# Another order of the weight loads in the attention mixer of a two-layer diffusion backbone

**Profile.** One profiled execution on the slowest core, in us unless ns is written; L12 is line 12 of the kernel. 1 busy time (PEld: TensorE's weight loads), 2 busy tenths in 40 slices (PEclk: granted clock), 3 DMA queues, 4 the chain that ended last, 5 costly groups with the idle time before them and its releaser, 6 DMA issues.

```text
span 1889.0 us, 23199 instructions
## 1 busy us (share of the span) xinstructions
PE 1826.8 (97%) x8928; PEld 1465.4 (78%) x8928; DVE 1325.6 (70%) x1268; ACT 996.3 (53%) x887; POOL 69.3 (4%) x65
## 2 busy tenths in 40 slices
PE   7999899999999999879999999999999999999997
PEld 2677787888888778577888888888888888888886
DVE  3654834544544557548889888888888888888887
ACT  2422323312222243536777777677777777777774
POOL 2100311000000020020000000000000000000000
PEclk9999999999999999888999999999999999999999
DMA  9454256322222363526989889989989999889894
GB/s 360 170 189 156 92 195 226 112 89 99 81 92 109 112 237 134 223 74 247 357 334 360 346 340 355 353 340 348 349 344 349 337 354 356 337 350 351 339 354 153
DMA packets 68567, 477.09 MB, mean 253 GB/s; under 512 B 7531, under 2 KB 9036, under 8 KB 11548
## 3 DMA queue, kind: packets, MB, share of 16 engines
q1 hardware_dynamic: 66176, 469.79, 65.5%
q0 software_dynamic: 1264, 4.20, 0.7%
q10 hardware_dynamic: 1068, 2.29, 0.4%
HBM read 475.20 MB, written 1.05 MB: 252 GB/s over the span
## 4 chain that ended last, share of the span: by engine, by line
PE 93%; DVE 2%; DMA 2%; POOL 1%; ACT 1%; issue 1%; SPq 0%; DVEq 0%; POOLq 0%; ACTq 0%
PE ps L1022 11%; PE ps L1024 11%; PE ps L1023 11%; PE ps L517 11%; PE ps L519 10%; PE ps L518 10%; PE ps L1052 6%; PE ps L1054 6%; PE ps L1053 6%; PE ps L535 2%; PE ps L990 2%; PE ps L1040 1%; DMA raw<-w_ada 1%; POOL ssum L2002 1%; PE ps L574 1%
## 5 line engine op out<-in xcount | busy, mean ns | idle before, releaser
L1454 DVE TENSOR_TENSOR wlo<-raw,whi 128x2048 fp32r<-128x2048 f32 x397 | 903.3, 2289 | 185.0 <-ACT whi L1103 184.0
L1103 ACT ACTIVATE whi<-raw 128x2048 fp32r<-128x2048 f32 x397 | 755.1, 1917 | 221.7 <-PE ps L1024 98.9
L1022 PE MATMUL ps<-whi,ghi 128*128 128x512 f32 x896 | 359.3, 401 | 1.6 <-DVE glo L1926 1.6
L1024 PE MATMUL ps<-whi,glo 128*128 128x512 f32 x896 | 354.3, 395 | 0.0
L1023 PE MATMUL ps<-wlo,ghi 128*128 128x512 f32 x896 | 354.0, 395 | 0.0
L517 PE MATMUL ps<-hhi,whi 128*128 128x512 f32 (+1 forms) x784 | 289.1, 369 | 4.9 <-DVE hlo L1531 3.3
L519 PE MATMUL ps<-hhi,wlo 128*128 128x512 f32 (+1 forms) x784 | 285.8, 365 | 0.0
L518 PE MATMUL ps<-hlo,whi 128*128 128x512 f32 (+1 forms) x784 | 285.8, 364 | 0.0
L1024 PEld LDWEIGHTS ps<-whi,glo 128*128 128x128 f32 x896 | 169.2, 189 | 39.7
L1022 PEld LDWEIGHTS ps<-whi,ghi 128*128 128x128 f32 x896 | 169.4, 189 | 38.1 <-issue 1.8
L1023 PEld LDWEIGHTS ps<-wlo,ghi 128*128 128x128 f32 x896 | 169.4, 189 | 35.6
(11 more groups left out here) (278 smaller groups left out, 1694.7 us busy)
## 6 DMA issues: line engine op xcount, KB each, us to landing
raw<-w_moe SPq DMA_DIRECT2D x337, 1024.0 KB, 5.5
raw<-w_ffn SPq DMA_DIRECT2D x33, 1024.0 KB, 5.0
raw<-w_ada SPq DMA_DIRECT2D x24, 1024.0 KB, 5.9
raw<-w_oda SPq DMA_DIRECT2D x24, 1024.0 KB, 5.9
raw<-w_in SPq DMA_DIRECT2D x10, 1024.0 KB, 7.2
raw<-w_oin SPq DMA_DIRECT2D x9, 1024.0 KB, 6.3
raw<-w_out SPq DMA_DIRECT2D x4, 1024.0 KB, 4.8
raw<-w_oout SPq DMA_DIRECT2D x4, 1024.0 KB, 4.8
```

Of the source, the lines that this page charges most:

```text
L1022: mm(ps[bank][:], ghi[:, k], w[0], start=(k == 0), stop=False)
L1024: m = mm(ps[bank][:], glo[:, k], w[0], start=False, stop=(k == KT - 1))
L1103: return nc.scalar.activation(dst, src, ACT.Copy, scale=scale)
L1454: vv.tensor_tensor(wlo[:, at % SPLIT], raw[:, slot], whi[:, at % SPLIT].bitcast(F32), ALU.subtract).then_inc(raw_free[slot], 1)
```

**Old kernel.**

| | before |
|---|---|
| time, median of 3 runs (lowest, highest) | 1893.07 us (1890.76, 1894.17) |
| profiled execution: time, span | 1890.93 us, 1889.0 us |
| TensorE matmul (PE) busy | 1826.8 us, 97% |
| VectorE (DVE), ScalarE (ACT) busy | 1325.6 us (70%), 996.3 us (53%) |
| chain that ended last | PE 93%, DVE 2%, DMA 2% |
| mean split of a block, ScalarE L1103 / VectorE L1454 | 1917 ns / 2289 ns |
| first expert matmul (L1022) | 858.9 us after the start of the span |

**Computes.**

```python
def odd_layer(x, ctx, mod_x, mod_c, ...):
    sh1, sc1, g1, sh2, sc2, g2 = mod_x          # silu(c) @ o_ada_w + o_ada_b, six parts
    hc = modulate(ctx, norm1, csh1, csc1)       # context keys and values only
    p = modulate(x, norm1, sh1, sc1) @ w_in
    q, k, v, s = jnp.split(p, [...], axis=-1)
    y_att = window_attention(q, k, v, kc, vc, sink)       # 8 heads, 2 blocks of 128 queries
    y_sc = short_gated_conv_mix(s, sc_conv)
    x = x + g1 * (jnp.concatenate([y_att, y_sc], axis=-1) @ w_out)
    x = x + g2 * moe_swiglu(modulate(x, norm2, sh2, sc2), router_w, router_b, moe_wg, moe_wu, moe_wd)
```

**Patch.** The list of loads is reordered behind the last input block: output blocks 0 and 1, then all eight modulation blocks, then output blocks 2 and 3. Before, it was two modulation blocks, output block 0, two modulation blocks, output blocks 1 and 2, four modulation blocks, output block 3. The order in which TensorE uses the blocks stays. ScalarE and VectorE split output block 2 behind `attended(1)` and `attended_lo(1)`, not before the last heads, and one `through("oin", 7)` of VectorE comes two steps later.

```diff
@@ _sequence
     seq += [("oin", 0), ("oin", 1)] + [("oda", i) for i in range(UNIT, 2 * UNIT)]
-    seq += [("oin", b) for b in range(2, OWIN)]
-    for b in range(2):
-        seq += [("oda", 2 * UNIT + 2 * b), ("oda", 2 * UNIT + 2 * b + 1), ("oout", b)]
-    seq += [("oout", 2)] + [("oda", i) for i in range(2 * UNIT + 4, 3 * UNIT)] + [("oout", 3)]
+    seq += [("oin", b) for b in range(2, OWIN)] + [("oout", 0), ("oout", 1)]
+    seq += [("oda", i) for i in range(2 * UNIT, 3 * UNIT)] + [("oout", 2), ("oout", 3)]
     return seq
@@ ScalarE
             attended(0)
-            through("oout", 2)
             exponentials(3)
             odd_rows(2)
             copy_transposed(2)
             copy_transposed(3)
             attended(1)
+            through("oout", 2)
             for j in range(OWOUT):
@@ VectorE
-            through("oin", 7)
             local_scores(0, 0)
             qk_turn(2)
+            through("oin", 7)
             gated(10)
```

**Forecast.** The prediction took TensorE's chain in the second layer's mixer, waiting for modulation blocks behind output blocks in the load queue, to set the pace. 1893.1 less 3.9 gave 1889.2 us, range 1886.8 to 1891.8.

**Outcome.** About level: a run takes 0.29% less time than it did.

| | before | changed |
|---|---|---|
| time, median of 8 runs each | 1890.70 us | 1885.63 us |
| lowest, highest | 1888.63, 1894.17 us | 1884.55, 1887.30 us |
| ratio, changed to before | | 0.9971 (95%: 0.9960 to 0.9982) |
| span of the profiled execution | 1889.0 us | 1884.0 us |
| TensorE matmul busy | 1826.8 us | 1825.6 us |

The change makes the kernel 5.1 us faster by the medians, 5.5 us by the ratio, about 0.3%. The runs of before went on beside those of the changed kernel, so that their median is now 1890.70 us and not the 1893.07 us of the first three.

The account below looks back on a forecast made before the run.

Parts of the forecast that it names:

- the load order: Second layer's mixer, modulation blocks: three blocks left to fetch instead of five, TensorE goes on 3.2 to 4.5 us earlier.
- TensorE's clock: At the last modulation block: matmuls of 0.9 to 1.9 us; in the slower case clock and transfers take the gain back.
- the sum: Whole kernel: 1893.1 less 3.9 gives 1889.2 us; all that follows the modulation blocks moves along.
- the third output block's splits: Behind the last heads: 1.9 us of ScalarE and 2.3 of VectorE, ending near 813.2, hidden by 1.6 us.
- later start: Load queue at the modulation blocks: fetching in a row starts from 778.3 us instead of 776.9.
- the last block's matmuls: End of the modulation blocks: 0.9 to 1.9 us of matmuls after the last landing, then TensorE goes on at 788.6 to 789.9.
- The base: Time of the kernel before, from which the forecast subtracted its gain: 1893.1 us.

**Why the prediction was wrong.**

The forecast was 1889.2 us (1886.8 to 1891.8), 3.9 us below 1893.1; measured are 1885.63 us, 5.1 us below the 1890.70 us of the kernel before in the same session. The direction was right and the range missed.

**Where the gain comes from.** Two separate edits make it, and the one that the prediction left out gives the larger part of the time. (1) VectorE's split of the eighth input block was moved behind its first local scores (which it reads out of PSUM): this takes away a wait of 2.13 us of TensorE at the second pair of score matmuls. With this move alone in the old kernel the stretch up to the modulation blocks shrank from 60.46 to 58.39 us and the kernel took 1887.41 us against 1891.17; with the move alone taken out of the changed kernel the wait of 2.13 us came back and it took 1889.93 us instead of 1885.63. (2) The third output block is loaded behind the modulation blocks: TensorE's stretch over these blocks shrank from 17.69 to 14.64 us. With only this block moved in the old load order, and the other edits kept, it was 14.83 us and the kernel took 1885.81 us.

In device time the input split is the larger of the two. Alone it gives 3.8 us; the load order with the late split of the third output block, but without the input split, gives 1.2 us, not clear of the noise (ratio 0.9992, 0.9983 to 1.0001), and on top of the input split 1.8 us (1887.41 to 1885.63). The traces show one reason: from about 715 us to the last heads the input split alone saves 2.84 us, 2.07 from the wait and 0.63 behind the modulation blocks, where the clock was back earlier; the load order without it saves 2.90 us at the modulation blocks but loses 1.15 us behind them, where TensorE's clock stayed low for longer. Both together save 5.75 us there. The traces are of one execution each.

**The step that failed: the moved input split was left out of the sum.** The prediction took everything ahead of the modulation blocks to be unchanged and began its sum there. The diff named three moved lines, and it priced the load order and the third output block's splits, not `through("oin", 7)`. Its cost could be read in the trace of the kernel before: the row of TensorE's score matmuls with 2.13 us idle, ended by VectorE's local scores, right behind a VectorE split that had idled 5.06 us for ScalarE. That is 2.07 us of the 5.75 us by which the stretch up to the last heads got shorter.

The Trainium skill, page "TensorE: Matmul & The Clock Gate", section "Architectural detail: the array is 16× 32×32, not 1× 128×128", says that ScalarE and VectorE are strictly first in, first out. The trace agrees: VectorE stood 5.06 us before the split, while the scores behind it needed nothing of that block; with the split moved they began after 2.98 us of idle time.

**The load order: right in kind, its later start counted too small.** Forecast were 3.2 to 4.5 us: two blocks of 2.48 us no longer queue ahead of TensorE, the fetch starts 1.4 us later, and the last block's matmuls take 0.9 to 1.9 us. Measured are 3.05 us of the stretch over the modulation blocks, just under that range and 0.85 us under the 3.9 us that went into the sum. The spacing of 2.48 us stayed (782.09, 784.55, 787.03).

The later start was mis-sized. The forecast compared 776.9 us, where the queue had finished issuing the first of the five fetches, with the end of the split that releases the buffer in the new order. From release to release it is more: the buffer came free 0.91 us after TensorE had begun the modulation blocks before (the matmuls on one block), and comes free 2.86 us after in the changed kernel (777.11 against 774.25, the end of VectorE's split of the second output block). That is 1.95 us later, not 1.4. Two transfers, 4.96 us, less 1.95 are 3.0 us, and the last block landed 2.97 us earlier (12.78 against 15.75 us behind the first of these matmuls). The split that releases the buffer in the changed kernel, in VectorE's timeline, and the landing of the first of the five blocks before, where ScalarE waits for it:

```profile
774.82 2.29 DVE L1452 TENSOR_TENSOR wlo<-raw,whi 128x2048 fp32r<-128x2048 f32 x1
```

```profile
781.24 1.91 ACT L1103 ACTIVATE whi<-raw 128x2048 fp32r<-128x2048 f32 x1 [1.30 <-DMA raw<-w_oout]
```

The time from release to landing hardly changed (782.09 - 777.11 = 4.98 us, against 781.24 - 776.34 = 4.90). The matmuls on the last block took 1.86 us, near the slow end of the forecast. The third output block alone gives 2.46 of the 2.97 us; with output blocks 0 and 1 back in their old places the last modulation block landed 0.51 us later than in the changed kernel.

**TensorE's clock.** The prediction took the clock as a spread of 0.9 to 1.9 us for the last block alone. It also sets how fast the matmuls behind go: 5.79 us at a granted clock of 1.00 in the changed kernel and 6.08 us at 0.89 in the one before, and with the input split put back the stretch up to the last heads took 16.37 instead of 14.59 us. This term, which the sum did not have, moved by up to 1.8 us between kernels with the same instructions there. What settles when the clock returns was not tried, so the 0.63 us that the changed kernel gained behind the modulation blocks (14.59 against 15.22 us) are not shown to belong to the change.

**The third output block's late split: right that it is hidden.** Forecast were 1.6 us of room; the changed kernel has 1.77 us. Nor is it needed: with both splits put back before the last heads the kernel took 1884.91 us, no more than the changed kernel's 1885.63 beyond the noise.

**The base, and luck.** 1893.07 us was the median of three runs, and 1890.70 that of eight: 2.4 us of the distance to the forecast. From the later base the forecast would have been 1886.8 us and its range 1884.4 to 1889.4, with the measured time inside it. That would have been partly luck: 2.07 us of input split were missing, and the load order, priced at 3.9 us, gave 3.05 us in the trace and 1.2 to 1.8 us in device time. The two errors pull in opposite directions.

**What to carry to other kernels.**

Price every moved line of a diff, the small one too: look in the trace before for the engine that idles at its old place, and for who waits for what comes behind it. In an engine with a fixed order, an instruction that waits for another engine should stand behind all that is ready, if the latter frees something for the critical engine. In a queue that feeds a ring of buffers, put what the critical engine needs next ahead of what it needs later; one block in the wrong place cost a transfer here: TensorE waited 4.66 us with it and 2.22 us without.

**What the runs showed of the hardware.**

- The stretch at the low clock behind a wait is not the same length in each kernel. In all six kernels the granted clock fell to 0.50 during or shortly behind an idle time of TensorE of 2.2 to 4.7 us; behind the modulation blocks it was 1.00 at once in four kernels, 0.89 on average over 6.08 us in the one before, and 0.72 over 7.22 us with the input split put back. The stretch from there to the last heads took 14.57 to 16.37 us for the same work, so a difference of 1.8 us between two profiled executions can be this alone.
- The 1 MB loads in a row moved 426 GB/s in the changed kernel (782.09 to 788.89 us) and 430 in the one before (783.73 to 793.12). The Trainium skill, page "DMA: Bandwidth & Descriptors", section "Where 436 GB/s comes from", gives about 358 GB/s as what binds transfers between HBM and SBUF, and 435 as the ceiling of the ports, and beside them a measured 425 for a large load. Here, with one core at work, the measurement lies by the last two and not by the first, and it decides.
- The time up to the mixer differed by 2.1 us between profiled executions with the same instructions there (713.74 to 715.86 us at the same ScalarE copy), so spans alone don't resolve a change of this size; stretches between two marks of the trace agree to 0.02 us (58.38 to 58.40 in four kernels) as long as the clock is the same.
